# A fused layer pair on one core: attention output split early into buffers of its own, gate sigmoids behind the attention, two weight remainders on VectorE

**Trace summary.** One profiled execution on the slowest core, in us unless ns is written; L12 is line 12 of the kernel. 1 busy time (PEld: TensorE's weight loads), 2 busy tenths in 40 slices (PEclk: granted clock), 3 DMA queues, 4 the chain that ended last, 5 costly groups with the idle time before them and its releaser, 6 DMA issues.

```text
span 1227.7 us, 21194 instructions
## 1 busy us (share of the span) xinstructions
PE 1155.5 (94%) x8388; PEld 978.1 (80%) x8388; DVE 466.1 (38%) x802; ACT 594.4 (48%) x867; POOL 916.2 (75%) x927
## 2 busy tenths in 40 slices
PE   7999799999899999999999989999899989999997
PEld 7899798677687888788987876878677977888785
DVE  5527555654544111102435566433434133111101
ACT  6374432433656445435554545755345446445433
POOL 4689854531298888796899998678898857888794
PEclk9999999999999999999999999999999999999999
DMA  9887432333165656565565544354675525656562
GB/s 337 269 275 214 121 88 88 103 107 102 65 217 168 201 178 186 169 200 161 144 169 145 145 139 138 105 155 150 197 252 172 155 85 161 198 177 186 169 198 94
DMA packets 182899, 202.10 MB, mean 165 GB/s; under 512 B 7529, under 2 KB 141073, under 8 KB 182033
## 3 DMA queue, kind: packets, MB, share of 16 engines
q1 hardware_dynamic: 177584, 185.78, 50.8%
q10 hardware_dynamic: 5216, 14.97, 3.5%
HBM read 196.51 MB, written 4.21 MB: 163 GB/s over the span
## 4 chain that ended last, share of the span: by engine, by line
PE 67%; POOL 15%; issue 7%; DVE 6%; ACT 4%; POOLq 0%; DMA 0%; ACTq 0%; DVEq 0%
PE ps L700 19%; PE ps L702 18%; PE ps L701 17%; POOL wlo L2654 15%; PE ps L697 11%; PE ps L705 2%; ACT whi L1309 1%; DVE x L1882 1%; DVE oalo L1874 1%; ACT L1309 0%; DVE red L2327 0%; ACT rl L1309 0%; DVE tmp L1879 0%; DVE hE L1874 0%; DVE gt L1874 0%
## 5 line engine op out<-in xcount | busy, mean ns | idle before, releaser
L2654 POOL TENSOR_TENSOR wlo<-raw,whi 128x256 fp32r<-128x256 f32 (+1 forms) x918 | 910.7, 1026 | 294.7 <-ACT whi L1309 293.3
L1309 ACT ACTIVATE whi<-raw 128x1024 fp32r<-128x1024 f32 x324 | 340.3, 1056 | 297.4 <-PE ps L702 267.0
L700 PE MATMUL ps<-whi,hThi 128*128 128x512 f32 (+1 forms) x656 | 264.5, 403 | 14.4 <-POOL wlo L2654 8.9
L702 PE MATMUL ps<-whi,hTlo 128*128 128x512 f32 (+1 forms) x656 | 255.9, 390 | 0.0
L701 PE MATMUL ps<-wlo,hThi 128*128 128x512 f32 (+1 forms) x656 | 255.4, 389 | 0.0
L700 PE MATMUL ps<-hThi,whi 128*128 128x256 f32 x568 | 166.6, 293 | 13.5 <-issue 4.1
L701 PE MATMUL ps<-hTlo,whi 128*128 128x256 f32 x568 | 161.3, 284 | 0.0
L702 PE MATMUL ps<-hThi,wlo 128*128 128x256 f32 x568 | 161.1, 284 | 0.0
L700 PEld LDWEIGHTS ps<-whi,hThi 128*128 128x128 f32 x656 | 123.9, 189 | 46.5 <-issue 18.6
L702 PEld LDWEIGHTS ps<-whi,hTlo 128*128 128x128 f32 x656 | 124.0, 189 | 26.5
L701 PEld LDWEIGHTS ps<-wlo,hThi 128*128 128x128 f32 x656 | 124.2, 189 | 21.9
(11 more groups left out here) (386 smaller groups left out, 1538.7 us busy)
## 6 DMA issues: line engine op xcount, KB each, us to landing
raw<-in_w_in SPq DMA_DIRECT2D x120, 512.0 KB, 3.6
raw<-in_ffn_w_in SPq DMA_DIRECT2D x176, 256.0 KB, 3.1
raw<-in_ffn_w_down SPq DMA_DIRECT2D x44, 512.0 KB, 4.2
raw<-in_w_mkv SPq DMA_DIRECT2D x16, 512.0 KB, 6.4
raw<-in_ada_w SPq DMA_DIRECT2D x8, 512.0 KB, 5.6
raw<-in_w_o SPq DMA_DIRECT2D x8, 512.0 KB, 4.3
raw<-in_w_branch_a SPq DMA_DIRECT2D x8, 512.0 KB, 3.7
raw<-in_w_branch_b SPq DMA_DIRECT2D x8, 512.0 KB, 3.7
```

The costliest lines, as they stand in the source:

```text
L700: e.matmul(o, l[0], r[0], start=start, stop=False)
L702: return e.matmul(o, l[1], r[0], start=False, stop=stop)
L1309: return e.activation(o, i, f, **k)
L2654: p = e.tensor_tensor(wlo[c % NHL][:, o], raw[i % NRAW][:, o], whi[c % NHL][:, o], ALU.subtract)
```

**Timings so far.**

| | before |
|---|---|
| median of 3 runs | 1231.42 us (1228.05 to 1234.56) |
| profiled execution's own time | 1229.5 us |
| its span | 1227.7 us |
| PE (matmul) busy | 1155.5 us, 94% |
| GpSimd (POOL) busy | 916.2 us, 75% |
| ScalarE (ACT) busy | 594.4 us, 48% |
| VectorE (DVE) busy | 466.1 us, 38% |
| ScalarE table loads | 39, 50.0 us |
| GpSimd remainders `wlo` | 918 instructions, 910.7 us |
| PE waiting for a `wlo` of GpSimd | 17.4 us in 17 waits |

**Computes.**

```python
h = rmsnorm(x, mix_pre_g[l])
q_a, f_a, i_a, g_a, q_b, k_b, v_b, f_b, gates = jnp.split(h @ w_in[l], IN_OFFSETS, axis=-1)
o_a = hgrn2_chunkwise(...)
o_a = rmsnorm(o_a.astype(x.dtype), hg_norm_g[l]) * jax.nn.silu(g_a)
y_a = o_a @ w_branch_a[l]
o_b = fox_attention(...)
y_b = o_b.astype(x.dtype) @ w_branch_b[l]
gate = jax.nn.sigmoid((gates + b_gate[l]).astype(jnp.float32)).reshape(B, S, N_BRANCH, D)
y = (gate[:, :, 0] * y_a.astype(jnp.float32) + gate[:, :, 1] * y_b.astype(jnp.float32)).astype(x.dtype)
x = x + rmsnorm(y @ w_out[l], mix_post_g[l])

h = rmsnorm(x, mem_pre_g[l])
mem_n = rmsnorm(mem, mem_kv_g[l])
x = x + rmsnorm(mem_cross_attention(h, mem_n, w_mq[l], w_mkv[l], w_mo[l]), mem_post_g[l])

h = rmsnorm(x, ffn2_pre_g[l])
x = x + 0.5 * rmsnorm(swiglu(h, ffn2_w_in[l], ffn2_w_down[l]), ffn2_post_g[l])
```

**Modification.** The FoX output gets a pair of its own, `ob`, in the memory that the HGRN chain's buffers have left, and its four pieces are split from the second slab of `ba0` on. `finish fox` moves ahead of `ba`. The sigmoids of the four gate products no longer follow the product but stand at four places between the branch products' slabs. VectorE takes two of GpSimd's weight remainders: the third slab of `mv0` and the last slab of all. In the memory attention, two of the four copies of the turned probabilities go to ScalarE. In the RWKV chain the exponential of `esc` stands a step later, and GpSimd's zeroing of `AD` moves from the start of the HGRN chain to the place ahead of the first feed-forward layer.

```diff
@@ -191,6 +197,18 @@
 
         k = max(i for i, d in enumerate(self.todo) if d[0] == "unit" and d[1].grp == grp and d[1].kh == kh)
         self.todo[k:k] = what
+
+    def remainders_by_vector(self):
+
+        units = [k for k, d in enumerate(self.todo) if d[0] == "unit" and d[1].kind != "gate"]
+        chosen = []
+        for n, k in enumerate(units):
+            u = self.todo[k][1]
+            if (u.j if u.kind == "fm" else u.kh) in BY_VECTOR.get(u.grp, []):
+                chosen.append((units[n - 3 if u.grp == "mv0" else n - 2] + 1, u.slab))
+        for k, i in reversed(chosen):
+            self.by_vector.add(i)
+            self.todo.insert(k, ("remainder", i))
 
     def fm(self, grp, w, c0, n, ev, arg, lhs="h", gen=0):
 
...
@@ -353,19 +371,19 @@
             tm(f"gt{n}", w, [(7176 + 512 * n, 512)], "gt2", n, gen=3)
         self.before("gt3", 2, ("finish", "hgrn"), ("split", "oa"))
         do("load", "mix")
+        do("finish", "fox")
         for n in range(2):
             tm(f"ba{n}", rows["w_branch_a_2"], [(512 * n, 512)], "pa", ("gt", n), "oa")
-            if n == 0:
-                do("finish", "fox")
-        for piece in (0, 1):
-            self.before("ba1", piece + 2, ("split", "ob", piece))
-        do("split", "ob", 2)
-        do("split", "ob", 3)
+        for piece, grp, kh in [(0, "ba0", 1), (1, "ba0", 1), (2, "ba0", 2), (3, "ba0", 3)]:
+            self.before(grp, kh, ("split", "ob", piece))
+        second_gates = [(0, "ba0", 2), (1, "ba1", 1), (2, "ba1", 3), (3, "bb0", 1)]
         do("load", "mem")
         do("start", "toh2")
         for n in range(2):
             tm(f"bb{n}", rows["w_branch_b_2"], [(512 * n, 512)], "pb", ("gt", n), "oa", gen=1)
             do("open", "toh2", 2 * n + 2)
+        for n, grp, kh in second_gates:
+            self.before(grp, kh, ("secondgate", n))
         do("steps", "toh2", 2)
         do("load", "memx")
         do("table")
...
@@ -455,12 +473,14 @@
                     now["pe"] = max(now["pe"], ready[c])
                     step(c)
             else:
+                if what == "remainder":
+                    now["v"] = max(now["v"], now["pe"]) + 1.2
                 order.append((what, *d))
         assert not running, running
         return order
 
 
-SIGNALS = ["vecs", "const", "small", "bias_out", "hk", "row", "final", "mem0", "mem1", "mem_k", "mem_x", "k_out", "m_out", "con", "out", "hi", "lo", "mm", "ev_v", "ev_a", "lhs",
+SIGNALS = ["vecs", "const", "small", "bias_out", "hk", "row", "final", "mem0", "mem1", "mem_k", "mem_x", "k_out", "m_out", "con", "out", "hi", "lo", "lo_v", "mm", "ev_v", "ev_a", "lhs",
            "ada", "pre_pe", "pre_v", "pre_a", "split_a", "post_v", "post_a", "turn_pe",
            "turn_a", "norm_pe", "norm_a", "norm_v", "bias_pe", "bias_v", "rw_pe", "rw_v", "rw_a", "h0_pe", "h0_v", "h0_a",
            "h0_g", "h1_pe", "h1_v", "h1_a", "h1_g", "ds_pe", "ds_v", "ds_a", "toh_pe", "toh_a", "hg_pe", "hg_v", "hg_a",
...
@@ -584,6 +606,7 @@
         hs.close()
         os_, O = scope()
         oa = [O("oahi", [P, 8, 256], F32R), O("oalo", [P, 8, 256], F32R)]
+        ob = [O("obhi", [P, 8, 256], F32R), O("oblo", [P, 8, 256], F32R)]
         os_.close()
         zs.close()
         bias_dram = nc.dram_tensor("bias_scratch", (8, 384), F32, kind="Internal").ap()
...
@@ -649,7 +673,7 @@
                 parts, shape, plain = slabs[i]
                 old = i - NRAW
                 if old >= 0:
-                    w.wait_ge(S["mm" if slabs[old][2] else "lo"], ("use", old) if slabs[old][2] else old)
+                    w.wait_ge(S["mm" if slabs[old][2] else remainder_by[old]], ("use", old) if slabs[old][2] else old)
                 dst = view(raw[i % NRAW], shape)
                 for at, src in parts:
                     d = dst if at is None else dst[:, :, at[0]:at[0] + at[1]]
...
@@ -1251,15 +1275,15 @@
                 for t in range(2):
                     w.wait_ge(v_, ("p", t))
                     for h0 in (0, 2):
-                        b = bank("side", ("ml", "pT", t, h0), "ml_v", ("pT", t, h0))
+                        b = bank("side", ("ml", "pT", t, h0), "ml_a" if h0 else "ml_v", ("pT", t, h0))
                         for j in range(2):
                             for k in range(2):
                                 m = turned(b, (2 * j + k) * 128, z[t][:, h0 + j, k * 128:k * 128 + 128])
                         m.then_inc(pe.tick(("pT", t, h0)), 1)
                     yield
-                w.wait_ge(v_, ("pT", 1, 2))
                 w.wait_ge(S["ev_v"], ("mv1", 1))
                 for f in range(0, 8, 2):
+                    w.wait_ge(S["ml_v" if f < 4 else "ml_a"], ("pT", 1, 0 if f < 4 else 2))
                     b = bank("side", ("ml", "o", f), "lhs", ("oa", 3, f + 1, 1))
                     for j in range(2):
                         for k in range(2):
...
@@ -1444,10 +1468,11 @@
                     w.wait_ge(S["pre_pe"], ("gs", u.arg - 1))
                 act(gp[:, :], PS[bank_of[u.grp,]][:, 0:256], ACT.Copy).then_inc(S["ev_a"].tick((u.grp,)), 1)
 
-            def gt2_out(u, t):
-                o = tmv("gt")[:, t, 512 * u.arg:512 * u.arg + 512]
-                w.wait_ge(S["ev_v"], (u.grp, t))
-                act(o, o, ACT.Sigmoid).then_inc(S["ev_a"].tick((u.grp, t)), 1)
+            def second_gate(n):
+                for t in range(2):
+                    o = tmv("gt")[:, t, 512 * n:512 * n + 512]
+                    w.wait_ge(S["ev_v"], (f"gt{n}", t))
+                    act(o, o, ACT.Sigmoid).then_inc(S["ev_a"].tick((f"gt{n}", t)), 1)
 
             def ga_out(u, t):
                 act(tmv("ga")[:, t, 512 * u.arg:512 * u.arg + 512], PS[bank_of[u.grp, t]][:, :], ACT.Sigmoid).then_inc(
...
@@ -1512,13 +1537,11 @@
                     S["turn_a"].tick((tag, u)), 1)
 
             def split(name, piece=None):
-                src, dst = {"ya": (za, ya), "yb": (zb, yb), "oa": (Z["ga"], oa), "ob": (Z["qb"], oa)}[name]
+                src, dst = {"ya": (za, ya), "yb": (zb, yb), "oa": (Z["ga"], oa), "ob": (Z["qb"], ob)}[name]
                 for s, key in {"ya": [("h0_v", (2, "y")), ("h1_v", (3, "y"))], "yb": [("ds_v", ("y", 7))],
                                "oa": [("hg_a", ("T", 6))],
                                "ob": [("fx_v", ("o", 7))]}[name]:
                     w.wait_ge(S[s], key)
-                if name == "ob":
-                    w.wait_ge(S["mm"], ("use", first_slab["ba1"] + piece))
                 for f, n in PIECES[name] if piece is None else PIECES[name][piece:piece + 1]:
                     act(dst[0][:, f:f + n, :], src[:, f:f + n, :], ACT.Copy).then_inc(S["split_a"].tick((name, f + n - 1)), 1)
 
...
@@ -1548,16 +1571,15 @@
                     act(bt[:, f:f + 2, :], PS[bank_of["len", f]][:, :].rearrange("p (j t) -> p j t", j=2), ACT.Sqrt).then_inc(
                         a_.tick(("len", f)), 1)
                 yield
-                for _ in range(5):
-                    yield
-                w.wait_ge(S["rw_v"], "esc")
-                act(esc[:, :], esc[:, :], ACT.Exp).then_inc(a_.tick("esc"), 1)
-                yield
+                for _ in range(6):
+                    yield
                 ARv = AR[:, :, :, :, :].rearrange("p f c a t -> p (f c) a t")
                 w.wait_ge(S["rw_v"], "lwc")
                 act(ARv[:, :, 0, :], lw[:, :, :].rearrange("p f (c t) -> p (f c) t", c=2), ACT.Exp).then_inc(a_.tick("A"), 1)
                 act(ARv[:, :, 1, :], cc[:, :, :].rearrange("p f (c t) -> p (f c) t", c=2), ACT.Exp).then_inc(a_.tick("R"), 1)
                 act(kt[:, :, :], cc[:, :, :], ACT.Exp, scale=-1.0).then_inc(a_.tick("K"), 1)
+                w.wait_ge(S["rw_v"], "esc")
+                act(esc[:, :], esc[:, :], ACT.Exp).then_inc(a_.tick("esc"), 1)
                 yield
                 for _ in range(3):
                     yield
...
@@ -1730,8 +1752,11 @@
                         i = act(z[t][:, h, :], z[t][:, h, :], ACT.Exp, bias=red[:, t, 0, h:h + 1], accum_out=red[:, t, 1, h:h + 1])
                     i.then_inc(a_.tick(("p", t)), 1)
                     yield
-                yield
-                yield
+                for t in range(2):
+                    w.wait_ge(S["ml_pe"], ("pT", t, 2))
+                    act(Z["gt"][:, 12:16, t * 128:t * 128 + 128], PS[bank_of["ml", "pT", t, 2]][:, :].rearrange("p (j q) -> p j q", j=4),
+                        ACT.Copy).then_inc(a_.tick(("pT", t, 2)), 1)
+                    yield
                 for s, key in free_h("oa", 2):
                     w.wait_ge(S[s], key)
                 for f in range(0, 8, 2):
...
@@ -1796,7 +1821,7 @@
 
             def memx_load():
                 w.wait_ge(S["m_out"], "out")
-                for s, key in free_h("oa", 1):
+                for s, key in free_h("oa", 0):
                     w.wait_ge(S[s], key)
                 for z, d in zip(oa, m_dram):
```

(57 more changed lines are left out.)

**Predicted.** TensorE was taken to bound the kernel, so only its standing or lower-clock time could be won. Gains of 4.3 + 1.2 + 0.9 + 1.0 = 7.4 us took 1231.4 to 1224.0 us, range 1216.0 to 1231.0.

**Effect.** Change in run time: -1.6%.

The changed kernel takes 1211.55 us (median; 1209.83 to 1212.77) where the kernel before took 1232.99 us (1228.05 to 1243.14) beside it: a ratio of 0.984, 95% interval 0.981 to 0.988, some 20 us less. The profiled execution took 1211.47 us, with a span of 1209.7 us instead of 1227.7 us.

A forecast was written before the change was run, and what follows sets the result against it.

The forecast's parts named there:

- the last term: Postponed sigmoids, the other moved remainder and scattered shifts of interleaving, with little waiting behind them: 1 us of gain.
- The boundary: Between the branch products, an early split of the attention output removes a 3.06 us stand and 1.5 us of clock; counted 4.3.
- The slab of `mv0`: The other moved remainder takes one slab off GpSimd, with little waiting behind it; part of the 1 us rest.
- Memory attention: TensorE stands 1.30 us behind four VectorE copies taking 2.47 us; two copies on ScalarE win about 1.2 us.
- The end: TensorE stands 1.79 us for GpSimd's last remainder; on VectorE it takes about 1.4 us, winning about 0.9 us.
- The strongest counter-case: Early subtraction held 8.9 us in its new place, TensorE stands some 8 us, kernel about 1234 us; slower had chance 0.08.

**Why the prediction was wrong: the small parts, sized at 1 us together, gave some 10 us.**

**What was forecast.** 1224.0 us, a gain of 7.4 us: 4.3 us at the boundary of the two branch products, 1.2 us in the memory attention, 0.9 us at the end, and 1 us for all the rest (postponed sigmoids, the third slab of `mv0` by VectorE, shifts of interleaving). Measured were 1211.55 us, against 1232.99 us beside it, and 18.0 us less span in the traces. The direction was right; the time fell outside the range of 1216 to 1231 us.

**The step that failed** is the last term. In the traces the rest gave some 10 us in its place: 4.3 us in the HGRN and FoX stages by the sigmoids, 1.9 us at the end of the mix by the `mv0` slab, 1.7 us by the zeroing of `AD` and 2.1 us in the RWKV stage. With the sigmoids put back alone (and their time in the plan) the two stages in question took 4.35 us longer and the kernel 1214.14 us. With `mv0`'s slab on GpSimd again, the zeroing back and the RWKV exponential a step earlier the kernel took 1220.45 us; the three stages took 3.15, 1.68 and 0.8 us longer. Not all of this is sure: 1.6 us of the sigmoids' and 0.8 to 1.5 us of the zeroing's share came only in traces in which the clock fell there, and the RWKV share isn't shown, as kernels that do the same differ by 2.1 to 2.8 us in that stage. Without these, 4.8 to 5.4 us are left, still about five times the 1 us. The forecast called the waiting behind these parts little, had counted the slow matmuls behind a stand at the branch boundary alone, and hadn't asked whether what was moved sat on a chain that TensorE waits for.

**Main cause of the measured gain.** TensorE does the same work and stands less at seven places, where it had waited for late steps of VectorE, ScalarE and GpSimd; three of these stretches also had a lower granted clock (0.92, 0.96 and 0.96): 3.7 us at the branch boundary, 4.3 us in the HGRN and FoX stages, 2.6 us in the memory attention, 1.9 us at the end of the mix, 1.7 us at the start of HGRN, 2.1 us in RWKV (its cause not shown) and 1.2 us at the end. No single part carries it; the largest share, 4.3 of 18.0 us, comes from moving the sigmoids.

**The sigmoids.** Before, the gates' sigmoids stood between the exponentials of the attention chains, and TensorE stood for the accumulator of the `ga` product. First the kernel before, then the changed one, at the same slab:

```profile
822.85 1.04 ACT L1309 ACTIVATE whi<-raw 128x1024 fp32r<-128x1024 f32 x1
...
823.91 1.28 ACT L1309 ACT_TABLE_LOAD   x1
...
825.21 1.08 ACT L1309 ACTIVATE ga<-ps 128x512 f32<-128x512 f32 x2
825.90 1.28 DVE L1874 TENSOR_TENSOR ga<-ga,ps 128x512 f32<-128x512 f32 x2 [1.49 <-ACT ga L1309]
...
826.65 0.50 PE L700 MATMUL ps<-whi,hThi 128*128 128x512 f32 x1 [2.31 <-DVE ga L1874]
...
830.21 0.78 PE L700 MATMUL ps<-whi,hThi 128*128 128x512 f32 x1
...
817.55 1.28 ACT L1333 ACT_TABLE_LOAD   x1
...
818.84 1.08 ACT L1333 ACTIVATE ga<-ps 128x512 f32<-128x512 f32 x2
...
819.17 1.03 PE L729 MATMUL ps<-con,z1f 128*128 128x128 f32 x8
819.54 1.28 DVE L1901 TENSOR_TENSOR ga<-ga,ps 128x512 f32<-128x512 f32 x2 [1.27 <-ACT ga L1333]
...
820.28 0.50 PE L724 MATMUL ps<-whi,hThi 128*128 128x512 f32 x1
```

Before, the table load and the sigmoid of `ga` come after the exponentials, and TensorE has nothing to do until 826.65 us; its turns of the probabilities (L705) come only afterwards, at 828.65 us, and the matmuls around them take 0.63 to 0.78 us instead of 0.39 us. In the changed kernel the same table load and sigmoid take as long, but more of TensorE's work lies beside them: between the chain's last products of keys and queries and the slab in question TensorE has ten groups of three weight matmuls instead of eight, and the turns (L729 at 819.17 us) ahead of the slab. The table loads fell only from 39 to 37. What differs more is the order: the plan, with no ScalarE time booked for a gate, orders the chain's turns one slab earlier. That the order does it is read from the two traces; moving the turns with the sigmoids left in place wasn't tried.

**The boundary.** The forecast: a subtraction that took 9.60 us was held by GpSimd's unbroken run, so an early split wins 3.06 us of stand and 1.5 us of clock, 4.3 us. That GpSimd's work holds it was right: with GpSimd's remainders of the four slabs of the first branch product's second half cut to 32 of 1024 columns and nothing else changed, the longest subtraction took 1.22 us and the stand was gone. The run was longer than the 10.44 us that the forecast gives, which is where its view was cut off; in full, and its end beside the next remainders:

```profile
844.57 35.46 POOL L2654 TENSOR_TENSOR wlo<-raw,whi 128x256 fp32r<-128x256 f32 x48 [1.13 <-ACT whi L1309]
885.18 4.92 POOL L2654 TENSOR_TENSOR wlo<-raw,whi 128x256 fp32r<-128x256 f32 x7 [5.15 <-ACT whi L1309]
```

It ended at 880.03 us, when ScalarE, which stood 5.71 us for the same subtractions, had rounded no further slab for it. The size was a net: the FoX output's own buffers alone shortened the stage behind the boundary by 5.45 us and lengthened the first product by 1.82 us, since its splits go ahead of ScalarE's rounding of weights (measured with that part alone added to the kernel before).

**The slab of `mv0`.** The forecast took it for one slab off an engine that isn't the bottleneck. It ends GpSimd's run before VectorE's update of `x`, the head of the chain that TensorE waits for. Kernel before, then changed:

```profile
923.95 10.47 POOL L2654 TENSOR_TENSOR wlo<-raw,whi 128x256 fp32r<-128x256 f32 x15
...
931.10 4.40 DVE L1882 SCALAR_TENSOR_TENSOR x<-gt,st,x 128x1024 f32<-128x1024 f32 x1
...
941.51 1.07 PE L705 MATMUL ps<-con,gt 128*128 128x128 f32 x8 [2.38 <-DVE gt L1878]
...
910.66 9.10 POOL L2693 TENSOR_TENSOR wlo<-raw,whi 128x256 fp32r<-128x256 f32 x13
...
919.25 1.59 DVE L1909 SCALAR_TENSOR_TENSOR x<-gt,st,x 128x1024 f32<-128x1024 f32 x1
...
922.16 1.22 DVE L1901 TENSOR_TENSOR wlo<-raw,whi 128x1024 fp32r<-128x1024 f32 x1
...
927.79 1.06 PE L729 MATMUL ps<-con,gt 128*128 128x128 f32 x8 [0.39 <-DVE gt L1905]
```

The two runs are cut off at the start of the view; in full they last 25.26 and 11.20 us. The run ended at 934.42 us and the update at 935.50 us; now the run ends at 919.76 us, 0.51 us after the update began, and the update takes 1.59 us. With the slab put back on GpSimd the update took 4.42 us again. The idle time of TensorE fell from 2.38 to 0.39 us, although VectorE carries 1.22 us more. This hold was in the trace of the kernel before, in the same form as the one that the forecast used.

**Memory attention.** Forecast 1.2 us, for two of the four copies on ScalarE. Measured 2.6 us: the second normalisation also moved ahead of a pause of the chain, so that the 1.53 us stand between the two groups of turns went as well, besides 0.86 of the 1.30 us ahead of the product. This is read from the two traces; neither half was tried alone.

**Zeroing of `AD`.** I left this out of the sum. GpSimd zeroed for 1.81 us in the middle of its run of remainders, and TensorE waited 2.02 us behind it; the changed kernel has 1.45 us there:

```profile
636.82 1.81 POOL L2669 MEMSET AD<- 128x2048 f32 x1
...
642.77 0.47 PE L700 MATMUL ps<-whi,hThi 128*128 128x512 f32 x1 [2.02 <-POOL wlo L2654]
...
645.80 0.80 PE L700 MATMUL ps<-whi,hThi 128*128 128x512 f32 x1
...
640.04 0.47 PE L724 MATMUL ps<-whi,hThi 128*128 128x512 f32 x1 [1.45 <-POOL wlo L2693]
```

The stage shortened by 1.66 us (21.18 to 19.52 us). 0.2 to 0.8 us of it is the stand itself, since two other kernels that still zero there, but kept a clock of 1.00 (the one with the FoX buffers alone and the one with thinned remainders), took 20.35 and 19.70 us; the rest is the matmuls at the lower clock that follow it.

**The end.** Forecast 0.9 us, measured 1.18 us: the remainder took 1.23 us on VectorE instead of my 1.4 us.

**The strongest counter-case** was that the split would be held just as long in its new place. It wasn't: 0.88 to 1.23 us, inside an unbroken GpSimd run of 59.59 us. Its price of about 1234 us also isn't the sum of its terms, as 8 us on top of 1224.0 us give 1232 us.

**What to carry to other kernels.**

When an engine with spare time is relieved, look at what it holds up and not at its own share: one slab taken off GpSimd shortened the stage by 1.9 us, since a VectorE instruction had been held until GpSimd's run ended. Search the trace of the kernel before for every instruction whose longest case is several times its shortest, and cost each such place. Price a stand of a nearly always busy TensorE at its length, and give the slow matmuls that may follow it as the upper end of a range, since they came in some traces and not in others. And check for every part of a change, however small, which wait ends last in its stage.

**What the runs showed of the hardware.**

A VectorE instruction with both inputs in SBUF can be held for many GpSimd instructions, and not only for the one under way. The subtraction that began at 870.98 us ran until 880.58 us, 0.55 us after the end of a GpSimd run of 0.7 us instructions; the update of `x` (1.28 us undisturbed) took 4.40 to 4.42 us in the four kernels in which GpSimd kept `mv0`'s slab, and 1.59 and 1.63 us in the two where it didn't. The Trainium skill, page SBUF — State Buffer, section SBUF: two separate sides, says that of a VectorE instruction with two SBUF inputs and a GpSimd instruction that reads SBUF the one that starts first has the shared port pair for the whole instruction, and that the other is fully blocked. The trace agrees that they contend; by that rule the wait would be one GpSimd instruction of 0.7 us, and the traces have both that (0.88 to 1.23 us for the 0.68 us subtractions) and 9.60 us, so the measurement decides. What makes a hold last for the whole run stays open: the four early subtractions lay in an unbroken run too and took at most 1.23 us. The two cases differ on GpSimd's side as well. Beside the early subtractions the GpSimd instructions that start while one runs take 1.17 to 1.21 us instead of 0.75 us, so the two engines take turns; beside the 9.60 us subtraction each of them takes 0.72 to 0.74 us, and VectorE alone waits.

A stand can be followed by a stretch at the lower clock, and the stages that were traced at both were 0.8 to 2.9 us longer for it (HGRN start 21.18 us at 0.92 against 20.35 and 19.70 us at 1.00; memory attention, not yet changed, 36.40 us at 0.91 against 33.53 us at 1.00), with stands of 1.3 to 3.1 us ahead. After the 3.06 us stand the matmuls of 0.39 us came every 0.43 us instead of every 0.23 us from 882.20 to 885.19 us, and the stretch's mean granted clock was 0.94, which is part of the time at 1.2 GHz and the rest at 2.4 GHz. It doesn't follow every stand: the last three slabs, behind a stand of 1.79 us before and the same work in two other kernels, took 11.93 us at a clock of 1.00 and 13.5 us at 0.87. The Trainium skill, page TensorE: Matmul & The Clock Gate, section What's actually happening, gives just these two levels; the traces agree, with matmuls of this kind every 0.23 or every 0.43 us. Stands of 2 to 3 us are thus probably also a source of scatter: fourteen executions of the kernel before spread over 9 us, from 1226.19 us at a mean granted clock of 0.99 to 1235.23 us at 0.98, and four of the changed one over 3 us.
